# Eight rooms for the first half chunks, and loads in another order, in a hybrid attention block

## What was changed

- The first eight half chunks (32 to 39) get a room each: the four of `ada` and the four that the whole chunks had in `ada_more`. From chunk 40 on there are four rooms again.
- In the last input part the order of loads between weight units and chunks comes from a table (`HALVES_AT`: at unit u so many more chunks), in place of three chunks to two units from unit 51 on. Before unit 63 up to chunk 44 is asked for (before the change: up to chunk 49); before unit 71 up to chunk 51 (before: 52).
- In VectorE's loop over the attention steps the rotated product of the queries (step 8), the reads of the first two output groups (steps 6 and 10) and the softmax maxima stand ahead of the step's chunks.

```diff
--- before.py
+++ after.py
@@ -45,6 +45,7 @@
 WHOLE = 4
 
 
+A_FOUR = A_GA + 2 * ADA
 A_EARLY = 18
 A_X, A_OUT = A_GA + A_EARLY, A_GA + A_EARLY + 48
 
@@ -67,22 +68,27 @@
 
 def ada_slot(a):
 
-    return a % WHOLE if a < A_GA else (a - A_GA) % ADA
+    return a % WHOLE if a < A_GA else a - A_GA if a < A_FOUR else (a - A_FOUR) % ADA
 
 
 def ada_round(a):
 
-    return a // WHOLE + 1 if a < A_GA else (a - A_GA) // ADA + 1
+    return a // WHOLE + 1 if a < A_GA else 1 if a < A_FOUR else (a - A_FOUR) // ADA + 2
 
 
 def ada_before(a):
 
-    return a - WHOLE if a < A_GA else A_GA - WHOLE + (a - A_GA) // 2 if a < A_GA + ADA else a - ADA
+    if a < A_FOUR:
+        return a - WHOLE if a < A_GA else A_GA - WHOLE + (a - A_GA) // 2
+    return a - 2 * ADA if a < A_FOUR + ADA else a - ADA
 
 
 ADA_STOPS = ((4, 5, 6, 7, 8, 8, 8, 8, 8), (8, 9, 10, 11, 12, 13, 14, 15, 16),
              (16, 17, 18, 19, 20, 21, 22, 23, 24), (24, 25, 26, 27, 28, 29, 30, 31, 32),
              (32, 35, 38, 41, 43, 44, 46, 48, 50))
+
+
+HALVES_AT = ((51, 2), (53, 2), (55, 2), (57, 2), (59, 3), (61, 1), (63, 1), (65, 2), (67, 1), (69, 2), (71, 2))
 
 
 def ada_ahead(u):
@@ -91,7 +97,7 @@
         return (4, 4, 4, 5, 6, 7, 7, 8, 8)[u]
     if u < 17:
         return u
-    return 17 + (u - 17) // 2 if u < 48 else max(33, 32 + 3 * (u - 51) // 2)
+    return 17 + (u - 17) // 2 if u < 48 else A_GA + sum(n for at, n in HALVES_AT if u >= at)
 
 
 USE_XS = 0
@@ -251,7 +257,7 @@
         ld_x = [sem(f"ld_x{i}") for i in range(4)]
         raw_full = [sem(f"raw_full{i}") for i in range(LOADS)]
         whole_full = [sem(f"whole_full{i}") for i in range(WHOLE)]
-        ada_full = [sem(f"ada_full{i}") for i in range(ADA)]
+        ada_full = [sem(f"ada_full{i}") for i in range(2 * ADA)]
         hi_done = sem("hi_done")
         lo_pool, lo_vec = sem("lo_pool"), sem("lo_vec")
         unit_used = sem("unit_used")
@@ -365,7 +371,7 @@
 
             slot = ada_slot(a)
             if a >= A_GA:
-                return ada[:, slot, :]
+                return ada[:, slot, :] if slot < ADA else ada_more[:, slot - ADA, :]
             return (ada if slot < 2 else ada_more)[:, slot % 2 * 2:slot % 2 * 2 + 2, :].rearrange("p s n -> p (s n)")
 
         def ada_landed(a):
@@ -1179,6 +1185,13 @@
 
             for t in range(STEPS):
                 todo = list(ada_at(t))
+                if t == H:
+                    ve.wait_ge(psum_ready, READY_ROT)
+                    ve.tensor_tensor(tmp2[:, :, :], quarters(latents), sin4, ALU.mult).then_inc(rope_turned, 1)
+                if t in (6, 10):
+                    read_group((t - 6) // 4)
+                if 0 <= t - H < SOFT:
+                    soft_max(t - H)
                 for a in todo[:1]:
                     ada_tile(a)
                 if t < H:
@@ -1190,13 +1203,6 @@
                     ve.wait_ge(fox_filled, 2)
                     ve.tensor_tensor_scan(foxA[0:H, :], cols[0:H, C_ONE:C_ONE + 1].to_broadcast([H, S]), fx, 0.0,
                                           ALU.mult, ALU.add).then_inc(forget_step, 1)
-                if t == H:
-                    ve.wait_ge(psum_ready, READY_ROT)
-                    ve.tensor_tensor(tmp2[:, :, :], quarters(latents), sin4, ALU.mult).then_inc(rope_turned, 1)
-                if 0 <= t - H < SOFT:
-                    soft_max(t - H)
-                if t in (6, 10):
-                    read_group((t - 6) // 4)
                 if t == H + 4:
                     sum_outputs(0)
                     ve.wait_ge(out_summed, 1)
```

## The computation

```python
mod = silu(c) @ w_ada + b_ada                     # 2048 x 12288, six vectors: shift, scale, gate, twice
h = rms_norm(x, norm_mix) * (1 + sc_a) + sh_a
p = h @ w_in                                      # 2048 x 3912: latents, rotary key, stick and fox q, k, v, gates
q = rms_norm(p_cq, q_norm) @ w_uq                 # latent 512 -> 8 heads of 128 + 64
kv = rms_norm(p_ckv, kv_norm) @ w_ukv             # latent 256 -> 8 heads of 128 + 128
o = concat(head_rms_norm(mla(q, kv, k_rope)),     # chunk-causal softmax
           head_rms_norm(stick_breaking(p_sb)),   # 8 heads of 64
           head_rms_norm(forgetting(p_fox)))      # 8 heads of 64
x = x + g_a * (o @ w_out)
h = rms_norm(x, norm_ffn) * (1 + sc_m) + sh_m
x = x + g_m * (relu(h @ w_ff1) ** 2 @ w_ff2)      # 2048 -> 8192 -> 2048
y = rms_norm(x, final_norm)
```

## The kernel as it stood

| | |
|---|---|
| time, median of 3 (lowest, highest) | 1165.52 us (1163.91, 1167.13) |
| profiled execution: time, span | 1168.35 us, 1166.5 us |
| busy share of PE, PEld, DVE, ACT, POOL | 95%, 92%, 65%, 45%, 25% |
| loads | 296.87 MB, mean 254 GB/s |
| chain that ended last | PE 83%, DVE 6%, DMA 5%, issue 3%, ACT 2%, POOL 1% |
| chunk products on DVE, line 907 (mean of one half chunk) | x44 55.5 us (1275 ns), x40 58.9 us, x24 38.7 us |
| idle time of DVE before the first of these groups | 23.7 us, of it 23.5 us for loads of chunks |

### One profiled run, no edit

How to read it: one execution, slowest core, us unless ns; L and a number is a source line. 1 busy time by engine, 2 the same in 40 slices (tenths; PEclk the granted TensorE clock), 3 DMA queues, 4 the chain that set the end, 5 groups by cost and what they waited for, 6 DMA issues and landing times.

```text
span 1166.5 us, 21543 instructions
## 1 busy us (share of the span) xinstructions
PE 1110.6 (95%) x9076; PEld 1072.3 (92%) x9076; DVE 762.0 (65%) x894; ACT 530.6 (45%) x657; POOL 291.1 (25%) x140
## 2 busy tenths in 40 slices
PE   7969999787999989999999999999999999999995
PEld 6969999786678989899999999999999999999995
DVE  6677768676888678878888455445555555455454
ACT  4634444355455356645444433433454454344341
POOL 3859888465405683000000000000000000000000
PEclk8989999988999999999999999999999999999998
DMA  9999998589765988488997666655656656665531
GB/s 381 415 365 398 382 376 319 202 337 374 242 199 204 393 333 301 156 291 305 330 332 227 205 195 199 190 193 198 194 185 199 197 183 201 196 198 185 198 126 72
DMA packets 76703, 296.87 MB, mean 254 GB/s; under 512 B 8512, under 2 KB 8640, under 8 KB 72512
## 3 DMA queue, kind: packets, MB, share of 16 engines
q1 hardware_dynamic: 76608, 295.50, 71.7%
HBM read 293.37 MB, written 2.10 MB: 253 GB/s over the span
## 4 chain that ended last, share of the span: by engine, by line
PE 83%; DVE 6%; DMA 5%; issue 3%; ACT 2%; POOL 1%; SPq 0%; DVEq 0%; ACTq 0%
PE ps L1458 48%; PE ps L1464 24%; PE ps L1627 3%; DMA ada<-in_ada 2%; PE ps L1476 2%; PE ps L1431 1%; DVE ada L907 1%; DMA raw<-in_weights 1%; POOL w_lo L812 1%; PE ps L1481 1%; DMA ada<-in_whole 1%; ACT w_hi L464 1%; PE ps L1437 1%; DVE qk L973 0%; PE ps L1637 0%
## 5 line engine op out<-in xcount | busy, mean ns | idle before, releaser
L464 ACT ACTIVATE w_hi<-raw 128x1024 fp32r<-128x1024 f32 x362 | 380.1, 1058 | 456.9 <-PE ps L1464 393.5
L885 DVE TENSOR_TENSOR w_lo<-raw,w_hi 128x1024 fp32r<-128x1024 f32 x256 | 315.7, 1240 | 258.3 <-ACT w_hi L464 257.3
L1458 PE MATMUL ps<-hT,w_hi 128*128 128x256 f32 x2944 | 369.4, 278 | 12.6 <-DVE hT L1060 5.8
L1458 PEld LDWEIGHTS ps<-hT,w_hi 128*128 128x128 f32 x2944 | 352.2, 189 | 15.7 <-issue 7.5
L812 POOL TENSOR_TENSOR w_lo<-raw,w_hi 128x1024 fp32r<-128x1024 f32 x106 | 259.2, 2463 | 105.2 <-ACT w_hi L464 104.8
L1458 PE MATMUL ps<-act,w_hi 128*128 128x256 f32 x2048 | 252.9, 276 | 0.0
L1458 PEld LDWEIGHTS ps<-act,w_hi 128*128 128x128 f32 x2048 | 241.6, 188 | 0.0
L1464 PE MATMUL ps<-hT,w_lo 128*128 128x256 f32 x1472 | 198.3, 277 | 0.0
L1464 PEld LDWEIGHTS ps<-hT,w_lo 128*128 128x128 f32 x1472 | 181.9, 188 | 0.1
L806 POOL TENSOR_TENSOR ssq<-ssq,sq 128x1024 f32<-128x1024 f32 x3 | 7.2, 2408 | 643.1 <-ACT sq L476 643.1
L1464 PE MATMUL ps<-act,w_lo 128*128 128x256 f32 x1024 | 136.9, 276 | 0.0
(11 more groups left out here) (238 smaller groups left out, 874.0 us busy)
## 6 DMA issues: line engine op xcount, KB each, us to landing
raw<-in_weights SPq DMA_DIRECT2D x362, 512.0 KB, 4.5
ada<-in_ada SPq DMA_DIRECT2D x128, 512.0 KB, 5.5
ada<-in_whole SPq DMA_DIRECT2D x16, 1024.0 KB, 7.8
ada_more<-in_whole SPq DMA_DIRECT2D x16, 1024.0 KB, 8.2
xT<-in_xt SPq DMA_DIRECT2D x4, 512.0 KB, 7.1
y<-tmp SPq DMA_DIRECT2D x2, 512.0 KB, 2.6
consts<-in_consts SPq DMA_DIRECT2D x1, 580.0 KB, 8.6
y<-sq SPq DMA_DIRECT2D x1, 512.0 KB, 2.6
```

The costliest lines, as they stand in the source:

```text
L464: sc.activation(w_hi[:, u % RING, :, :], raw[:, u % LOADS, :, :], ACT.Copy).then_inc(hi_done, 1)
L885: ve.tensor_tensor(w_lo[:, slot, :, :], raw[:, u % LOADS, :, :], w_hi[:, slot, :, :].bitcast(F32), ALU.subtract).then_inc(lo_vec, 1)
L1458: pe.matmul(acc[:, n, :], w, rhs[:, kt0 + k, half, :], start=first and k == 0 and n % 2 == 0 and half == 0, stop=False, skip_group_check=True)
```

## A guess before measuring

The prediction took the single load queue, VectorE's in-order list and TensorE as limits in turn. It summed 7 us for timely weights and 3.5 us for the earlier read to about 10.5 us saved: 1155 us, range 1149 to 1161.

## Measured

Run time went up by 1.7%.

The changed kernel took 1198.1 us in the median of four runs (1185.97 to 1210.27), against 1165.41 us for the kernel before. Two of the four runs are disturbed and left out of the comparison, which rests on 1188.06 and 1185.97 us: the ratio to before is 1.0169 (95% interval 1.0141 to 1.0197), slower by about 20 us. The forecast was 1155 us (1149 to 1161).

What follows compares the result with a forecast made beforehand.

Steps and rivals of the forecast that it cites:

- What follows is unchanged and moves forward: Everything after the last input part and attention start: same work, starting about 10.5 us earlier, giving 1155 us.
- VectorE's rotated product ahead of chunks brings little: Attention steps: moving the rotated product and maxima ahead of chunks gains little, as softmax steps run at TensorE's own pace.
- The softmax steps run at TensorE's own pace: Softmax steps: TensorE sets their pace, so the rotated product and maxima ahead of chunks bring little.
- slow work behind one wait: Last input part: 4.23 us wait for w_hi and slow unit behind it (3.44 us first half), within about 9 us loss.
- about 5 us sooner: TensorE's 5.96 us wait at 287.76: first stick outputs, read before chunks, ready about 5 us sooner; 3 to 4 us counted.
- The 7 us for timely weights: Last input part: eight rooms and fewer chunks ahead of units 59 to 71 save 7 of about 9 us lost.
- The sum of 10.5 us off the path: Whole path: 7 us from timely weights plus 3.5 us from the earlier read, about 10.5 us.
- The rival named in the prediction: Saturated attention steps: VectorE waits for chunks behind weights, all gain lost, about 1166 or 1170 us; 0.06 same, 0.03 slower.

## Review

### Why the prediction was wrong

The main cause of the 20 us: a new pause of 5.06 us ahead of the scores of the third softmax head let TensorE's clock fall from 1.00 to 0.50 (2.4 to 1.2 GHz), and the softmax steps, which had run at 1.00, then ran some 55 us at 0.50. From those scores to the first output unit they took 70.51 us in place of 45.48. With five idle products put into that pause the changed kernel took 1159.67 us; with a pause of 6.93 us made there in the kernel before, and nothing else, it took 1197.78 us. The kernel before took 1166.24 us beside them.

- "What follows is unchanged and moves forward" is the step that failed. Only TensorE's part moved by the whole amount. The third softmax scores also need a chain that runs from VectorE's chunks over VectorE's rotated product of the queries to GpSimd's add and to foxB, an operand that GpSimd makes for these scores. In the kernel before both arrived together (TensorE at 303.0 us, the first of two foxB operands, made from 301.86 to 303.68, just before it), so this chain showed no wait there and was not priced. It moved by 5.3 us, TensorE by 10.6, and the rest became a wait. The forecast had said that VectorE's rotated product ahead of chunks brings little; it is the link that decides when TensorE may go on, and it still stood behind the chunks of the step before.
- "The softmax steps run at TensorE's own pace" was right, and was read wrongly: that pace is not a constant. Before as after TensorE is busy without a gap from 322 to 350 us, with 175 products at 1.00 and 97 at 0.50. The forecast counted slow work behind one wait, that for w_hi (3.44 us for the first half of a unit), but took the others at their own length and did not ask what the clock does behind them.
- The kernel before has a pause of much the same length, 5.96 us for VectorE's read of the first outputs, and the clock falls in it as well. But it stands ahead of TensorE's own rotated product of the queries, four passes of 512 columns, and the clock is back at 1.00 by 296 us, when the softmax scores begin. The change took away a pause whose loss of clock was soon made good and brought one where it was not. With VectorE's new order alone, on the old rooms and loads, the pause at the new place was 3.95 us, shorter than the old one, and the kernel took 1183.02 us; with the new rooms and loads alone, where a pause of 4.88 us stays at the old place, 1164.13 us. So it is the place that sets the price, and not the length.
- The early read did what was forecast for the read itself: the wait for it went from 5.96 to 0.84 us, the "about 5 us sooner" of which the forecast counted 3 to 4. With the pause filled, VectorE's order was worth 4.5 us of the whole time (1164.13 to 1159.67).
- The 7 us for timely weights were too many. TensorE's time from the first unit of the last input part to the first scores of the stick-breaking heads was 63.72 us before (175.72 to 239.44), and 63.22 and 62.36 us in two other kernels with the old loads (the one with the made pause and the one with VectorE's order alone). With the new loads it was 60.99 and 61.09 us (the kernel with the filled pause and the one with rooms and loads alone), and 63.32 us (174.24 to 237.56) in the changed kernel, where one slow VectorE instruction, shown below, cost a wait of 2.24 us. So the new loads are worth 1.3 to 2.7 us there, and alone they gained 2 us of the whole time. The wait of 4.23 us for w_hi is gone, but TensorE then waits for VectorE's additions, 2.91 and 2.05 us in the kernel with the filled pause: the second in line, VectorE's in-order list, was nearly as late as the loads.
- The sum of 10.5 us off the path was met where the softmax steps begin (10.56 us), but by luck, as the terms were others: 1.9 us at the first stick scores, 5.1 us of the read's wait, and the rest from products between the read and the softmax scores that now ran at full clock (8.60 us from 287.76 to 296.36 before, 5.14 us from 280.66 to 285.80 after). Even with the pause filled the whole gain was 6.6 us.
- The rival named in the prediction, chunks behind the weights that VectorE waits for, did not cause the loss: with the new rooms and loads alone the kernel gained 2 us.

The Trainium skill, "TensorE: Matmul & The Clock Gate", section "HAM oscillation — how this bites in real kernels", tells of a kernel whose waits for loads drop the clock, so that the work behind each wait starts at the lower level. The trace agrees that a wait drops it (0.77, then 0.50, inside the 6.93 us wait), and shows two prices for it: 5 to 8 us of slow work where TensorE's rotated product stands behind the wait, 52 to 57 us where the softmax steps do.

### What to carry to other kernels

Before a wait is removed, look for the next wait that the faster engine will meet, also where the trace shows none because both sides arrive together, and ask which work stands behind it: here a pause ahead of TensorE's rotated product was made good in 5 to 8 us, and one ahead of the softmax steps cost several times its own length. Compare the granted clock by stage before and after, not only busy time: here TensorE was busy for 28 of 28 us in both kernels, and the fewer products showed the lower clock. Where a pause at such a place can't be avoided, a few idle products into a free bank can hold the clock: here five of them were worth some 26 us (from 1.0169 to 0.9947 of the time of the kernel before, each measured beside it).

### What the runs showed of the hardware

- The same steps hold whichever clock they start with. Entered at 1.00 they stayed there (the kernel before, the one with the filled pause, the one with the new rooms and loads alone: 45.48 us each time). Entered at 0.50 they stayed at 0.50 with no wait of TensorE over 0.6 us, for 52 to 57 us in the changed kernel, in the one with VectorE's order alone and in the one with the made pause, until the later heads' steps, in which transposes of outputs stand too; in the changed kernel the clock was 0.86 from 352 to 362 us. Which of the products raised it was not tried.
- Pauses of 3.95, 5.06 and 6.93 us at this place each dropped the clock; the 0.58 us wait ahead of the next softmax scores, where the kernel before and the filled one ran at 1.00, did not. In the profiled run of the changed kernel a wait of 2.24 us, elsewhere, was also followed by slow work: the eight passes behind it took 3.59 us, and the like eight of the next unit 1.99 us.
- One VectorE instruction of 8x256 elements, the bias of the forget gates, took 5.47 us in the changed kernel's run. Its row and that of GpSimd beside it, the last four of six remainders (w_lo) made one behind the other:

```profile
194.75 5.47 DVE L1100 TENSOR_SCALAR tmp<-pT,cols 8x256 f32<-8x256 f32 x1
```

```profile
190.65 9.41 POOL L818 TENSOR_TENSOR w_lo<-raw,w_hi 128x1024 fp32r<-128x1024 f32 x4
```

It ended at 200.22 us, just behind GpSimd's remainders (200.06), and held up VectorE's addition, for which TensorE then waited 2.24 us. The Trainium skill, "GPSIMD Engine Reference", section "1. Specifications", says that GpSimd shares its SBUF interfaces with VectorE, with contention in VectorE's two-port mode or with two SBUF inputs. The end of the long one would fit that, but whether it ran in that mode no run shows, and in the kernel with the filled pause the same instruction took 0.85 us beside a like run of six remainders. What decides it stays open.
